# HGRN2 + band attention + MLP layer on 8 cores: a reordered HGRN2 loop, SiLU as sigmoid times x, and the final norm inside the MLP's last block

## The chip, the cores and the metric

The kernel runs on 8 cores of one Trainium2 chip, the same program on each. Each core computes 1,024 output tokens of one of four sequences (its "own" tokens) and reads the 1,024 tokens before them as history. The time is the device time of the slowest core in microseconds (us). The cores exchange nothing.

## What is computed (the reference, cut)

One layer: RMSNorm, one wide projection, two branches (an HGRN2 recurrence and a banded attention), a gated merge, an output projection, then a squared-ReLU MLP and a last RMSNorm. The change touches the recurrence branch and the last norm.

```python
f = jax.nn.sigmoid(hf);  g = lb + (1.0 - lb) * f        # forget gate
log_g = jnp.log(g);      kk = 1.0 - g
q = jax.nn.silu(hq) * (HG_DK ** -0.5)
# per 64-token chunk: b = cumsum(log_g)
#   o = (q*exp(b)) @ S + causal(q*exp(b) . kk*exp(-b)) @ v
#   S = exp(b_last) * S + (kk * exp(b_last - b))^T v
o = rms_norm(o, hg_norm_w) * jax.nn.silu(hg)
...
h = h + mixer_block(...)
u = rms_norm(h, norm_mlp_w)
h = h + jnp.square(jax.nn.relu(u @ w_up)) @ w_down
return rms_norm(h, norm_final_w)
```

## The kernel before

A small scheduler class holds one instruction list for each engine. `S.op` and `S.group` append work to an engine's list in the order in which the Python code runs, and put waits for earlier work in front of it (registers like `R["kh"]` say who reads and writes what; `excl` is a PSUM bank). So the order of the calls **is** the order in each engine's queue, and an instruction that waits holds everything behind it on that engine. All matrix work is recorded at L258 (matmul) and L262 (transpose), ACT work at L273, DVE work at L278 to L303, weight loads at L241.

The program runs in stages with a barrier between them: norm and transpose of 16 tiles; the HGRN2 loop; attention; merge; output projection; norm; MLP; final norm.

**The HGRN2 loop** (L623 to L652) has 32 iterations n: 8 heads, and for each 4 blocks of 512 tokens. Blocks 0 and 1 are history (they only need the state), blocks 2 and 3 are own tokens (they also need q, the output gate and the output). An iteration's pieces are:

- `load_qfg(n)`: on PE the projection q (own blocks only) and f, 16 matmuls of 512 columns each; on ACT Silu for q and two Sigmoids for f.
- `load_g(n)`: own blocks only, projection g and its Silu. `load_v(n)`: projection v and an ACT copy to `b_vT`.
- `elem_rest(n)`: the elementwise chain DVE scale, ACT Ln, DVE scan (a running sum), ACT Exp twice, DVE `b_kT`, `b_qT` (own), `b_kh`.
- `tr_part(n)`: 8 PE transposes of `b_kh` and `b_vT` into bank 3, and an ACT copy to `b_tok`.
- `u_part(n)`: 8 small matmuls (the chunk updates), for own blocks 4 more and a DVE mask; then 8 dependent DVE steps of the state; then an ACT cast of the states to bf16 (8 of them for an own block, 1 for block 1, none for block 0).
- `o_part(n)`: own blocks, 12 small matmuls into bank 7, and two ACT reads of it.
- `ms_part(n)`: own blocks, one PE matmul (a mean of squares), ACT Ln and Exp, two DVE products: the head norm and the gate.

Before, iteration n issues: `elem_rest(n)`, `ms_part(n-1)`, `load_qfg(n+1)`, `tr_part(n)`, `load_g(n+1)`, `u_part(n)`, `load_v(n+1)`, `o_part(n)`. So on PE the q and f projections of the next block stand between the start of a block's elementwise chain and its transposes, g between the transposes and the updates, and v between the updates and the output.

**The MLP** (L888 to L902) runs over 16 blocks of the hidden width. For each of 8 token tiles `emit_down_tt` issues 16 down matmuls into banks 4 to 7 and 4 DVE additions into the residual `hres`; between them `emit_up_unit` issues the next block's up projection. In the last block there is no up projection. The down group of a tile takes all four banks at once, so it waits for all four additions of the tile before. **The final norm** (L906 to L925) comes after a barrier: for each tile ACT Square with a sum, ACT Sqrt, DVE reciprocal, one DVE pass of 2,048 columns, and a store from the SP queue.

Of the kernel before, what the change touches and what calls it, by code (L numbers as in the profile page):

```python
# [320 lines left out]
def build_nc():  # L321
# [48 lines left out]
    with ExitStack() as es:  # L370
# [146 lines left out]
        f_sg2 = [f_sg, A.alloc([512], F32)]  # L517
        R["sg0"], R["sg1"] = S.reg("sg0"), S.reg("sg1")
# [14 lines left out]
        def load_qfg(n):  # L533
            h, blk = its[n]
            own = blk >= 2
            if own:
                pe_proj(n, 0, 0)
                S.op("act", ACTV(f_sq, B[0], AF.Silu), excl=[BR[0]], writes=[R["sq"]])
# [4 lines left out]
        def load_g(n):  # L543
            h, blk = its[n]
            if blk >= 2:
                pe_proj(n, 3, 0)
                S.op("act", ACTV(f_sg2[n % 2], B[0], AF.Silu), excl=[BR[0]], writes=[R["sg%d" % (n % 2)]])
# [5 lines left out]
        def elem_rest(n):  # L553
# [9 lines left out]
            if own:  # L563
                S.op("dve", STT(b_qT, f_sq, QS, f_eb, ALU.mult, ALU.mult), reads=[R["sq"], R["eb"]], writes=[R["qT"]])
# [4 lines left out]
        def ms_part(n):  # L569
# [6 lines left out]
            S.op("dve", STT(yaT[:, h, t0:t0 + 512], f_oT, hgw[:, 0:1], f_sg2[n % 2], ALU.mult, ALU.mult),  # L576
                 reads=[R["oT"], R["sg%d" % (n % 2)]] + CONS, writes=[R_ya], waw=False)
# [7 lines left out]
        def u_part(n):  # L585
# [9 lines left out]
            if own:  # L595
                fns = [MM(B[4][:, j * 128:(j + 1) * 128], b_kT[:, j * 128:(j + 1) * 128], b_qT[:, j * 128:(j + 1) * 128]) for j in range(4)]
                S.group("pe", fns, reads=[R["kT"], R["qT"]], excl=[BR[4]])
# [6 lines left out]
            if own:  # L604
# [4 lines left out]
        def o_part(n):  # L609
# [3 lines left out]
            for j in range(4):  # L613
                oc = B[7][:, j * 128:(j + 1) * 128]
                fns.append(MM(oc, b_tok[:, 4 + j, :], b_As[:, j * 128:(j + 1) * 128], True, False))
                for c in (2 * j, 2 * j + 1):
                    sprev = Sb[1 - par][:, 8, :] if c == 0 else Sb[par][:, c, :]
                    fns.append(MM(B[7][:, c * 64:(c + 1) * 64], sprev, b_qT[:, c * 64:(c + 1) * 64], False, c == 2 * j + 1))
            S.group("pe", fns, reads=[RSb[0], RSb[1], R["qT"], R["tok"], R["As"]], excl=[BR[7]])
# [3 lines left out]
        if RUN_P1:  # L623
# [3 lines left out]
            load_v(0)  # L627
            for n in range(NI):
                h, blk = its[n]
                own = blk >= 2  # L630
                if blk == 0:
                    S.op("dve", MEMSET(Sring[1][:, 8, :], 0.0), writes=[R["S"]])
                elem_rest(n)
                if n >= 1 and its[n - 1][1] >= 2:
                    ms_part(n - 1)
                if n + 1 < NI:
                    load_qfg(n + 1)
                tr_part(n)
                if n + 1 < NI:
                    load_g(n + 1)  # L640
                u_part(n)
                if n + 1 < NI:
                    load_v(n + 1)
# [243 lines left out]

        if RUN_P6:  # L888
# [4 lines left out]
            for fb in range(16):  # L893
                sb = ws.get()
                sa = ws.get() if fb + 1 < 16 else None
                for tt in range(8):
                    emit_down_tt(fb, tt, sb)
                    if sa is not None:
                        emit_up_unit(fb + 1, tt, sa)
                ws.release(sb)  # L900
                if sa is not None:
                    ws.release(sa)  # L902
        A.pop()
        phase_barrier()
# [84 lines left out]
```

How the kernel before makes its waits and increments, by code:

```python
    def _waits(self, eng, reads, writes, excl, waw):  # L55
        need = {}
        def add(tok, same_ok):
            key, sem, val, teng = tok
            if teng == eng and not same_ok:
                return
            if self.seen[eng].get(key, 0) >= val:
                return
            if key in need and need[key][1] >= val:
                return
            need[key] = (sem, val)
        for r in reads:
            for t in r.w.values():
                add(t, True)
        for w in writes:
            if waw:
                for t in w.w.values():
                    add(t, True)
            for t in w.r.values():
                add(t, True)
        for x in excl:
            for t in x.w.values():
                add(t, True)
            for t in x.r.values():
                add(t, True)
        for key, (sem, val) in need.items():
            self.seen[eng][key] = val
            self.streams[eng].append(lambda e, sem=sem, val=val: e.wait_ge(sem, val))
# [36 lines left out]
    def dma(self, q, fn, reads=(), writes=(), waw=True):  # L121
        i = self.dq_rr[q]
        self.dq_rr[q] = (i + 1) % self.NDQ
        slot = self.dq[q][i]
        (key, sem) = slot[0]
        if slot[1] > 0 and self.seen[q].get(key, 0) < 16 * slot[1]:
            v = 16 * slot[1]
            self.seen[q][key] = v
            self.streams[q].append(lambda e, sem=sem, v=v: e.wait_ge(sem, v))
        self._waits(q, reads, writes, (), waw)
        slot[1] += 1
        val = 16 * slot[1]
```

## Time and profile before

| | |
|---|---|
| median of 3 runs | 2790.57 us (2789.99 to 2924.56) |
| profiled execution | 2794.93 us; span of its slowest core, core 3, 2793.2 us |
| spans of the 8 cores | 2764.1 to 2793.2 us |
| PE busy | 2229.0 us (80%) |
| DVE busy | 985.0 us (35%) |
| ACT busy | 723.9 us (26%), of it 100 table loads, 128.3 us |
| POOL busy | 140.6 us (5%) |
| chain that ended last | PE 66%, ACT 10%, DVE 9%, DMA 7%, issue 6% |

PE's busy time is the time that its matmuls take at the clock granted then; a matmul at half the clock is busy twice as long. "Idle before" is the time in which an engine stood still ahead of a group of instructions, with what released it. All times are from the start of core 3's span.

### The profile page before, as it was taken

Reading aid. Unit: us, or ns where it says so; the run is one execution under the profiler, and the core shown is the slowest. Engines: PE = TensorE matmul, PEld = TensorE weight load, DVE = VectorE, ACT = ScalarE, POOL = GpSimd, SP = SyncE. Lnnn points to the kernel's source line nnn. Section 1 sums busy time; section 2 is a strip of 40 time slices with the busy share of each in tenths; the row PEclk is TensorE's granted clock in tenths of the full one; section 3 lists DMA queues with packets and bytes.
Section 4 is the critical chain, followed back from the end, with each engine's and each line's share of the span. In section 5 each row is a group of like instructions: output and inputs, shape, how many; then the busy total and the mean of one; then the engine's idle time right before and its main releaser. Section 6 shows DMA issues by size and latency. Waiting matters only on the chain.

```text
span 2793.2 us, 33042 instructions; the slowest of 8 cores (2764.1 to 2793.2 us)
## 1 busy us (share of the span) xinstructions
PE 2229.0 (80%) x12368; PEld 1094.3 (39%) x12368; DVE 985.0 (35%) x1755; ACT 723.9 (26%) x1142; POOL 140.6 (5%) x252
## 2 busy tenths in 40 slices
PE   1287777777688888988696878699999999999971
PEld 1243333333455555533242333444444444444420
DVE  2334444444332242211111112344444444444434
ACT  3455666656332343300010000400000000000002
POOL 2000000000000100000000000000000000000000
PEclk8698998989778877898898989799999999999996
DMA  9703333322532242223606294235434553345203
GB/s 180 151 1 31 31 31 30 31 23 23 84 31 24 24 54 31 31 35 56 88 4 91 48 193 76 45 52 90 70 61 64 89 88 62 61 78 88 47 1 135
DMA packets 195916, 169.92 MB, mean 61 GB/s; under 512 B 117680, under 2 KB 183216, under 8 KB 191408
## 3 DMA queue, kind: packets, MB, share of 16 engines
q0 software_dynamic: 190144, 130.03, 36.3%
q1 hardware_dynamic: 5616, 37.79, 3.9%
q8 instruction: 101, 1.65, 0.2%
q14 instruction: 55, 0.45, 0.1%
HBM read 289.44 MB, written 8.39 MB: 107 GB/s over the span
## 4 chain that ended last, share of the span: by engine, by line
PE 66%; ACT 10%; DVE 9%; DMA 7%; issue 6%; POOL 0%; DVEq 0%; ACTq 0%; SPq 0%; POOLq 0%
PE bank L258 64%; ACT arena L273 8%; DMA arena<-w_b 4%; DVE arena L287 4%; PE bank L262 2%; DVE arena L283 2%; ACT L273 2%; DMA arena<-xw 2%; DVE arena L278 1%; DMA arena<-w_out 1%; DVE arena L291 1%; DVE arena L295 0%; DVEq L84 0%; POOL arena L241 0%; ACTq L84 0%
## 5 line engine op out<-in xcount | busy, mean ns | idle before, releaser
L258 PE MATMUL bank<-arena 128*128 128x512 bf16 (+4 forms) x11664 | 2145.2, 347 | 318.1 <-ACT arena L273 104.1
L258 PEld LDWEIGHTS bank<-arena 128*128 128x128 bf16 (+1 forms) x11664 | 1017.3, 102 | 1435.5 <-issue 538.9
L283 DVE TENSOR_TENSOR arena<-arena,bank 128x512 f32<-128x512 f32 x608 | 417.8, 687 | 847.0 <-PE bank L258 804.7
L273 ACT ACTIVATE arena<-bank 128x512 f32<-128x512 f32 (+2 forms) x440 | 276.0, 635 | 1508.3 <-PE bank L258 1430.0
L273 ACT ACTIVATE arena<-arena 128x512 f32<-128x512 f32 (+6 forms) x362 | 229.7, 651 | 470.2 <-DVE arena L299 211.7
L262 PE MATMUL bank<-arena 128*128 128x128 f32 (+1 forms) x704 | 85.5, 286 | 193.9 <-DVE arena L278 155.6
L283 DVE TENSOR_TENSOR arena<-arena 128x512 bf16<-128x512 f32 (+3 forms) x209 | 142.7, 689 | 169.6 <-ACT arena L273 157.7
L262 PEld LDWEIGHTS bank<-arena 128*128 128x128 f32 (+1 forms) x704 | 77.3, 142 | 210.8 <-issue 210.8
L273 ACT ACT_TABLE_LOAD x100 | 128.3, 1283 | 43.8 <-PE bank L258 25.5
L241 POOL DMA_DIRECT2D arena<-w_in x64 | 76.0, 1200 | 1210.4 <-PE bank L258 1158.6
L287 DVE SCALAR_TENSOR_TENSOR arena<-arena,bank 128x128 f32<-128x128 f32 x256 | 88.6, 346 | 83.0 <-PE bank L258 59.0
L273 ACT ACTIVATE arena<-bank,arena 128x256 bf16<-128x256 f32 (+3 forms) x208 | 106.3, 511 | 39.6 <-PE bank L262 37.3
L287 DVE SCALAR_TENSOR_TENSOR arena<-bank,arena 128x384 f32<-128x384 f32 x128 | 69.8, 556 | 115.9 <-PE bank L258 111.6
L278 DVE TENSOR_SCALAR arena<-bank,arena 128x64 bf16<-128x64 f32 (+1 forms) x176 | 72.4, 411 | 41.1 <-PE bank L262 23.4
L287 DVE SCALAR_TENSOR_TENSOR arena<-arena 128x512 bf16<-128x512 f32 (+1 forms) x72 | 64.5, 915 | 47.9 <-ACT arena L273 43.0
L291 DVE TENSOR_TENSOR_SCAN arena<-arena 128x512 f32<-128x512 f32 x32 | 39.2, 1225 | 119.6 <-ACT arena L273 119.6
L303 DVE CAST arena<-bank 128x512 bf16<-128x512 f32 x16 | 11.1, 692 | 136.6 <-PE bank L258 136.6
L241 POOL DMA_DIRECT2D arena<-w_down x16 | 12.0, 753 | 818.1 <-PE bank L258 763.5
L295 DVE RECIPROCAL arena<-arena 128x1 f32<-128x1 f32 (+1 forms) x34 | 5.6, 166 | 114.5 <-ACT arena L273 114.3
L283 DVE TENSOR_TENSOR arena<-bank,arena 128x512 bf16<-128x512 f32 x16 | 11.1, 691 | 71.0 <-PE bank L258 71.0
L278 DVE TENSOR_SCALAR arena<-arena 128x2048 f32<-128x2048 f32 (+1 forms) x26 | 31.8, 1223 | 5.8 <-DVE arena L295 2.8
L295 DVE RECIPROCAL arena<-bank 128x1 f32<-128x1 f32 x128 | 21.0, 164 | 32.4 <-PE bank L258 31.8
(14 smaller groups left out, 81.0 us busy)
## 6 DMA issues: line engine op xcount, KB each, us to landing
arena<-w_up POOLq DMA_DIRECT2D x16, 2048.0 KB, 26.1
arena<-w_down POOLq DMA_DIRECT2D x16, 2048.0 KB, 17.0
arena<-w_in POOLq DMA_DIRECT2D x56, 512.0 KB, 20.0
arena<-xw SPq DMA_DIRECT2D x24, 1024.0 KB, 16.1
arena<-w_in POOLq DMA_DIRECT2D x8, 2048.0 KB, 18.4
arena<-w_out POOLq DMA_DIRECT2D x4, 2048.0 KB, 44.4
out<-arena SPq DMA_DIRECT2D x8, 1024.0 KB, 3.9
arena<-w_a POOLq DMA_DIRECT2D x4, 1024.0 KB, 31.3
```

The lines of the kernel that those rows point to most:

```text
L241: self.S.dma("pool", lambda e, o=o, i=i: e.dma_start(out=o, in_=i), writes=[reg], waw=False)
L258: return lambda e: e.matmul(out, lhsT=lhsT, rhs=rhs, start=start, stop=stop)
L262: return lambda e: e.transpose(out=out, in_=in_, identity=ident)
L273: return lambda e: e.activation(out=out, in_=in_, func=func, **kw)
L278: return lambda e: e.tensor_scalar(out=out, in0=in0, scalar1=s1, scalar2=None, op0=op0)
L283: return lambda e: e.tensor_tensor(out=out, in0=in0, in1=in1, op=op)
L287: return lambda e: e.scalar_tensor_tensor(out=out, in0=in0, scalar=scalar, in1=in1, op0=op0, op1=op1)
L291: return lambda e: e.tensor_tensor_scan(out=out, data0=d0, data1=d1, initial=0.0, op0=ALU.mult, op1=ALU.add)
L295: return lambda e: e.reciprocal(out=out, in_=in_)
L303: return lambda e: e.tensor_copy(out=out, in_=in_)
```

## The change

Three edits. (1) The HGRN2 loop is reordered: the elementwise chain of block 0 is issued ahead of the loop, and iteration n issues `tr_part(n)`, `load_qfg(n+1)`, `u_part(n)` without the cast, `load_g(n+1)`, `load_v(n+1)`, the cast (`cast_part(n)`), `ms_part(n-1)`, `elem_rest(n+1)`, `o_part(n)`. `b_qT` gets a second buffer and the gate a third, for the longer lives. (2) Each Silu becomes an ACT Sigmoid and a DVE product with the PSUM bank. (3) The final norm is issued tile by tile in the last MLP block, in place in `hres`, its weight is loaded at the start of the MLP, and the barrier ahead of it is gone.

```diff
--- before.py
+++ after.py
@@ -514,8 +514,10 @@
         QS = 128.0 ** -0.5
         its = [(h, blk) for h in range(8) for blk in range(4)][:P1_NIT]
         hslot = {}
-        f_sg2 = [f_sg, A.alloc([512], F32)]
-        R["sg0"], R["sg1"] = S.reg("sg0"), S.reg("sg1")
+        f_sg2 = [f_sg, A.alloc([512], F32), A.alloc([512], F32)]
+        R["sg0"], R["sg1"], R["sg2"] = S.reg("sg0"), S.reg("sg1"), S.reg("sg2")
+        b_qT2 = [b_qT, A.alloc([512], BF16)]
+        R["qT0"], R["qT1"] = S.reg("qT0"), S.reg("qT1")
 
         def slot_of(n):
             h, blk = its[n]
@@ -535,7 +537,8 @@
             own = blk >= 2
             if own:
                 pe_proj(n, 0, 0)
-                S.op("act", ACTV(f_sq, B[0], AF.Silu), excl=[BR[0]], writes=[R["sq"]])
+                S.op("act", ACTV(f_sq, B[0], AF.Sigmoid), excl=[BR[0]], writes=[R["sq"]])
+                S.op("dve", TT(f_sq, f_sq, B[0], ALU.mult), reads=[R["sq"]], excl=[BR[0]], writes=[R["sq"]])
             pe_proj(n, 1, 1)
             S.op("act", ACTV(f_ga, B[1], AF.Sigmoid), excl=[BR[1]], writes=[R["ga"]])
             S.op("act", ACTV(f_sn, B[1], AF.Sigmoid, scale=-1.0), excl=[BR[1]], writes=[R["sn"]])
@@ -544,7 +547,9 @@
             h, blk = its[n]
             if blk >= 2:
                 pe_proj(n, 3, 0)
-                S.op("act", ACTV(f_sg2[n % 2], B[0], AF.Silu), excl=[BR[0]], writes=[R["sg%d" % (n % 2)]])
+                S.op("act", ACTV(f_sg2[n % 3], B[0], AF.Sigmoid), excl=[BR[0]], writes=[R["sg%d" % (n % 3)]])
+                S.op("dve", TT(f_sg2[n % 3], f_sg2[n % 3], B[0], ALU.mult), reads=[R["sg%d" % (n % 3)]], excl=[BR[0]],
+                     writes=[R["sg%d" % (n % 3)]])
 
         def load_v(n):
             pe_proj(n, 2, 2)
@@ -561,7 +566,7 @@
             S.op("act", ACTV(f_lg, f_bb, AF.Exp, scale=-1.0), reads=[R["bb"]], writes=[R["lg"]])
             S.op("dve", STT(b_kT, f_sn, omlh, f_lg, ALU.mult, ALU.mult), reads=[R["sn"], R["lg"]] + CONS, writes=[R["kT"]])
             if own:
-                S.op("dve", STT(b_qT, f_sq, QS, f_eb, ALU.mult, ALU.mult), reads=[R["sq"], R["eb"]], writes=[R["qT"]])
+                S.op("dve", STT(b_qT2[n % 2], f_sq, QS, f_eb, ALU.mult, ALU.mult), reads=[R["sq"], R["eb"]], writes=[R["qT%d" % (n % 2)]])
             eb3 = f_eb.rearrange("p (c t) -> p c t", t=64)
             S.op("dve", TT(b_kh.rearrange("p (c t) -> p c t", t=64), b_kT.rearrange("p (c t) -> p c t", t=64),
                            eb3[:, :, 63:64].broadcast_to([128, 8, 64]), ALU.mult), reads=[R["kT"], R["eb"]], writes=[R["kh"]])
@@ -573,8 +578,8 @@
             S.op("act", ACTV(f_os, f_os, AF.Exp, scale=-0.5), reads=[R["os"]], writes=[R["os"]])
             S.op("dve", TT(f_oT, f_oT, f_os, ALU.mult), reads=[R["oT"], R["os"]], writes=[R["oT"]])
             t0 = (blk - 2) * 512
-            S.op("dve", STT(yaT[:, h, t0:t0 + 512], f_oT, hgw[:, 0:1], f_sg2[n % 2], ALU.mult, ALU.mult),
-                 reads=[R["oT"], R["sg%d" % (n % 2)]] + CONS, writes=[R_ya], waw=False)
+            S.op("dve", STT(yaT[:, h, t0:t0 + 512], f_oT, hgw[:, 0:1], f_sg2[n % 3], ALU.mult, ALU.mult),
+                 reads=[R["oT"], R["sg%d" % (n % 3)]] + CONS, writes=[R_ya], waw=False)
 
         def tr_part(n):
             fns = [TR(BTb[:, j * 128:(j + 1) * 128], b_kh[:, j * 128:(j + 1) * 128], ident_b) for j in range(4)]
@@ -593,15 +598,19 @@
                 fns.append(MM(B[5 + hh][:, j * 128:(j + 1) * 128], b_tok[rows, j, :], b_tok[rows, 4 + j, :]))
             S.group("pe", fns, reads=[R["tok"]], excl=[BR[5], BR[6]])
             if own:
-                fns = [MM(B[4][:, j * 128:(j + 1) * 128], b_kT[:, j * 128:(j + 1) * 128], b_qT[:, j * 128:(j + 1) * 128]) for j in range(4)]
-                S.group("pe", fns, reads=[R["kT"], R["qT"]], excl=[BR[4]])
+                fns = [MM(B[4][:, j * 128:(j + 1) * 128], b_kT[:, j * 128:(j + 1) * 128], b_qT2[n % 2][:, j * 128:(j + 1) * 128]) for j in range(4)]
+                S.group("pe", fns, reads=[R["kT"], R["qT%d" % (n % 2)]], excl=[BR[4]])
                 S.op("dve", TT(b_As, B[4], maskA, ALU.mult), reads=CONS, excl=[BR[4]], writes=[R["As"]])
             for c in range(8):
                 ub = B[5 + c % 2][:, (c // 2) * 128:(c // 2 + 1) * 128]
                 sin = Sring[1 - par][:, 8, :] if c == 0 else Sring[par][:, c, :]
                 S.op("dve", STT(Sring[par][:, c + 1, :], sin, f_eb[:, c * 64 + 63:c * 64 + 64], ub, ALU.mult, ALU.add),
                      reads=[R["S"], R["eb"]], writes=[R["S"]], excl=[BR[5 + c % 2]])
-            if own:
+
+        def cast_part(n):
+            h, blk = its[n]
+            par = blk % 2
+            if blk >= 2:
                 S.op("act", ACTV(Sb[par][:, 1:9, :], Sring[par][:, 1:9, :], AF.Copy), reads=[R["S"]], writes=[RSb[par]], waw=False)
             elif blk == 1:
                 S.op("act", ACTV(Sb[par][:, 8, :], Sring[par][:, 8, :], AF.Copy), reads=[R["S"]], writes=[RSb[par]], waw=False)
@@ -615,8 +624,8 @@
                 fns.append(MM(oc, b_tok[:, 4 + j, :], b_As[:, j * 128:(j + 1) * 128], True, False))
                 for c in (2 * j, 2 * j + 1):
                     sprev = Sb[1 - par][:, 8, :] if c == 0 else Sb[par][:, c, :]
-                    fns.append(MM(B[7][:, c * 64:(c + 1) * 64], sprev, b_qT[:, c * 64:(c + 1) * 64], False, c == 2 * j + 1))
-            S.group("pe", fns, reads=[RSb[0], RSb[1], R["qT"], R["tok"], R["As"]], excl=[BR[7]])
+                    fns.append(MM(B[7][:, c * 64:(c + 1) * 64], sprev, b_qT2[n % 2][:, c * 64:(c + 1) * 64], False, c == 2 * j + 1))
+            S.group("pe", fns, reads=[RSb[0], RSb[1], R["qT%d" % (n % 2)], R["tok"], R["As"]], excl=[BR[7]])
             S.op("act", ACTV(f_oT, B[7], AF.Copy), excl=[BR[7]], writes=[R["oT"]])
             S.op("act", ACTV(b_os, B[7], AF.Square), excl=[BR[7]], writes=[R["os"]])
 
@@ -625,22 +634,25 @@
             load_qfg(0)
             load_g(0)
             load_v(0)
+            S.op("dve", MEMSET(Sring[1][:, 8, :], 0.0), writes=[R["S"]])
+            elem_rest(0)
             for n in range(NI):
                 h, blk = its[n]
                 own = blk >= 2
-                if blk == 0:
-                    S.op("dve", MEMSET(Sring[1][:, 8, :], 0.0), writes=[R["S"]])
-                elem_rest(n)
+                if blk == 0 and n > 0:
+                    S.op("dve", MEMSET(Sring[1][:, 8, :], 0.0), reads=[RSb[1]], writes=[R["S"]])
+                tr_part(n)
+                if n + 1 < NI:
+                    load_qfg(n + 1)
+                u_part(n)
+                if n + 1 < NI:
+                    load_g(n + 1)
+                    load_v(n + 1)
+                cast_part(n)
                 if n >= 1 and its[n - 1][1] >= 2:
                     ms_part(n - 1)
                 if n + 1 < NI:
-                    load_qfg(n + 1)
-                tr_part(n)
-                if n + 1 < NI:
-                    load_g(n + 1)
-                u_part(n)
-                if n + 1 < NI:
-                    load_v(n + 1)
+                    elem_rest(n + 1)
                 if own:
                     o_part(n)
                 if blk == 3 and n >= 1:
@@ -885,6 +897,24 @@
                 hv = hres[:, tt, cg * 512:(cg + 1) * 512]
                 S.op("dve", TT(hv, hv, B[4 + cg], ALU.add), reads=[R_h[tt]], excl=[BR[4 + cg]], writes=[R_h[tt]])
 
+        wrep = A.alloc([2048], F32)
+        junk = A.alloc([2048], BF16)
+        ssq = A.alloc([8], F32)
+        sd = A.alloc([8], F32)
+        rstd = A.alloc([8], F32)
+        R7 = {n: S.reg(n) for n in ["wrep", "nr"]}
+        S.dma("sp", DMA(wrep, wfin_d), reads=[PH], writes=[R7["wrep"]])
+        S.op("dve", MEMSET(ssq, 0.0), reads=[PH], writes=[R7["nr"]])
+
+        def emit_final(tt):
+            S.op("act", ACTV(junk, hres[:, tt, :], AF.Square, accum=ssq[:, tt:tt + 1]), reads=[R_h[tt], PH], writes=[R7["nr"]])
+            S.op("act", ACTV(sd[:, tt:tt + 1], ssq[:, tt:tt + 1], AF.Sqrt, bias=eps_c[:, 0:1], scale=1.0 / 2048.0),
+                 reads=[R7["nr"]] + CONS, writes=[R7["nr"]])
+            S.op("dve", RECIP(rstd[:, tt:tt + 1], sd[:, tt:tt + 1]), reads=[R7["nr"]], writes=[R7["nr"]])
+            S.op("dve", STT(hres[:, tt, :], hres[:, tt, :], rstd[:, tt:tt + 1], wrep, ALU.mult, ALU.mult),
+                 reads=[R_h[tt], R7["nr"], R7["wrep"]], writes=[R_h[tt]])
+            S.dma("sp", DMA(out_d[tt * 128:(tt + 1) * 128, :], hres[:, tt, :]), reads=[R_h[tt]])
+
         if RUN_P6:
             sa = ws.get()
             for un in range(8):
@@ -897,31 +927,14 @@
                     emit_down_tt(fb, tt, sb)
                     if sa is not None:
                         emit_up_unit(fb + 1, tt, sa)
+                    else:
+                        emit_final(tt)
                 ws.release(sb)
                 if sa is not None:
                     ws.release(sa)
-        A.pop()
-        phase_barrier()
-
-        A.push()
-        wrep = A.at(H_off, [2048], F32)
-        ost = [A.at(H_off + 8192 * (1 + i), [2048], F32) for i in range(2)]
-        junk = A.at(H_off + 8192 * 3, [2048], BF16)
-        ssq = A.alloc([8], F32)
-        sd = A.alloc([8], F32)
-        rstd = A.alloc([8], F32)
-        R7 = {n: S.reg(n) for n in ["wrep", "o0", "o1", "nr"]}
-        S.dma("sp", DMA(wrep, wfin_d), reads=[PH], writes=[R7["wrep"]])
-        S.op("dve", MEMSET(ssq, 0.0), reads=[PH], writes=[R7["nr"], R7["o0"], R7["o1"]])
-        for tt in range(8):
-            u = tt % 2
-            S.op("act", ACTV(junk, hres[:, tt, :], AF.Square, accum=ssq[:, tt:tt + 1]), reads=[R_h[tt], PH], writes=[R7["nr"]])
-            S.op("act", ACTV(sd[:, tt:tt + 1], ssq[:, tt:tt + 1], AF.Sqrt, bias=eps_c[:, 0:1], scale=1.0 / 2048.0),
-                 reads=[R7["nr"]] + CONS, writes=[R7["nr"]])
-            S.op("dve", RECIP(rstd[:, tt:tt + 1], sd[:, tt:tt + 1]), reads=[R7["nr"]], writes=[R7["nr"]])
-            S.op("dve", STT(ost[u], hres[:, tt, :], rstd[:, tt:tt + 1], wrep, ALU.mult, ALU.mult),
-                 reads=[R_h[tt], R7["nr"], R7["wrep"]], writes=[R7["o%d" % u]])
-            S.dma("sp", DMA(out_d[tt * 128:(tt + 1) * 128, :], ost[u]), reads=[R7["o%d" % u]])
+        else:
+            for tt in range(8):
+                emit_final(tt)
         A.pop()
         S.finish()
         S.replay()
```

## Rows read from the trace of the kernel before

**Rows 1.** Windows by stage: length, busy us by engine, clock, DMA share, GB/s.

```profile
161.80:722.70 560.90, 424.90 (x2276) 190.80 (x2274) 228.71 (x455) 336.30 (x434) 34.94 (x29) 0.88 0.32 28
...
2680.80:2744.20 63.40, 36.67 (x128) 13.90 (x128) 21.94 (x33) 0.00 (x0) 0.00 (x0) 0.86 0.00 0
2744.20:2793.20 49.00, 0.00 (x0) 0.00 (x0) 20.24 (x19) 18.38 (x24) 0.00 (x0) 0.50 0.48 193
```

**Rows 2.** PE groups in the HGRN2 stage: busy us, mean ns, idle before, releaser.

```profile
L258 PE MATMUL bank<-arena 128*128 128x512 bf16 x1508 | 379.4, 413 | 30.2 <-ACT arena L273 30.1
L262 PE MATMUL bank<-arena 128*128 128x128 bf16 x256 | 21.3, 231 | 38.3 <-DVE arena L283 33.0 <-ACT arena L273 5.3
L258 PE MATMUL bank<-arena 128*128 128x128 bf16 x128 | 16.3, 230 | 27.3 <-ACT arena L273 27.3
L258 PE MATMUL bank<-arena 64*128 64x128 bf16 x256 | 14.9, 244 | 36.6 <-ACT arena L273 36.6
```

**Rows 3.** The scan of the HGRN2 loop: count, min/median/max ns, first and last start.

```profile
L291 DVE TENSOR_TENSOR_SCAN arena<-arena x32: 1224/1225/1227, 161.8 to 702.3; 128x512 f32<-128x512 f32 x32
```

**Rows 4.** Timeline of PE in head 3: start, us, operation, idle before it.

```profile
391.50 14.41 PE L258 MATMUL bank<-arena 128*128 128x512 bf16 x72
406.79 0.61 PE L262 MATMUL bank<-arena 128*128 128x128 bf16 x8 [0.87 <-DVE arena L283]
408.09 7.72 PE L258 MATMUL bank<-arena 128*128 128x512 bf16 x44 [0.70 <-ACT arena L273]
```

**Rows 5.** Timeline of ACT around the same chain.

```profile
399.38 0.58 ACT L273 ACTIVATE arena<-bank 128x512 bf16<-128x512 f32 x1
399.97 1.28 ACT L273 ACT_TABLE_LOAD   x1
401.27 0.63 ACT L273 ACTIVATE arena<-arena 128x512 f32<-128x512 f32 x1
403.32 1.15 ACT L273 ACTIVATE arena<-arena 128x512 f32<-128x512 f32 x2 [1.42 <-DVE arena L291]
...
417.01 1.06 ACT L273 ACTIVATE arena<-arena 128x1024 bf16<-128x1024 f32 x1 [3.34 <-DVE arena L287]
...
424.74 0.67 ACT L273 ACTIVATE arena<-bank,arena 128x512 f32<-128x512 f32 x1
```

**Rows 6.** Timeline of DVE around the same chain.

```profile
404.57 1.35 DVE L287 SCALAR_TENSOR_TENSOR arena<-arena 128x512 bf16<-128x512 f32 x2 [1.35 <-ACT arena L273]
405.84 0.69 DVE L283 TENSOR_TENSOR arena<-arena 128x512 bf16<-128x512 bf16 x1
...
432.13 0.69 DVE L283 TENSOR_TENSOR arena<-bank,arena 128x512 bf16<-128x512 f32 x1 [3.79 <-PE bank L258]
432.74 3.50 DVE L287 SCALAR_TENSOR_TENSOR arena<-arena,bank 128x128 f32<-128x128 f32 x8
...
437.62 0.44 DVE L279 TENSOR_SCALAR arena<-arena 128x512 f32<-128x512 f32 x1
```

**Rows 7.** Timeline, last HGRN2 iteration: the transposes with nothing left ahead of them.

```profile
706.93 1.01 PE L262 MATMUL bank<-arena 128*128 128x128 bf16 x8 [5.98 <-DVE arena L283]
```

**Rows 8.** Windows of three stretches in which PE starts again after a wait.

```profile
378.30:381.90 3.60, 3.60 (x16) 1.47 (x17) 2.26 (x7) 0.00 (x0) 0.00 (x0) 0.50 0.02 5
420.47:426.30 5.83, 5.83 (x14) 2.03 (x15) 2.59 (x4) 4.03 (x6) 0.47 (x1) 0.50 0.94 76
2710.60:2716.60 6.00, 6.00 (x15) 2.14 (x16) 0.00 (x0) 0.00 (x0) 0.00 (x0) 0.50 0.00 0
```

**Rows 9.** Page, section 5: the table loads of ACT.

```profile
L273 ACT ACT_TABLE_LOAD x100 | 128.3, 1283 | 43.8 <-PE bank L258 25.5
```

**Rows 10.** Timeline of the last MLP block and of the final norm.

```profile
2684.57 3.06 DVE L283 TENSOR_TENSOR arena<-arena,bank 128x512 f32<-128x512 f32 x4 [3.87 <-PE bank L258]
...
2751.72 1.91 ACT L273 ACTIVATE arena<-arena 128x2048 bf16<-128x2048 f32 x1 [4.76 <-DVE arena L287]
...
2754.49 2.35 DVE L287 SCALAR_TENSOR_TENSOR arena<-arena 128x2048 f32<-128x2048 f32 x1
```

## Prediction

> **What bounds the kernel now.** I first read the table of windows by stage. The HGRN2 loop takes 560.9 us of the 2793.2 us span, and PE is busy for 424.9 us of it at a mean granted clock of 0.88. The last MLP block takes 63.4 us and the final norm 49.0 us with PE idle [rows 1]. Those three stretches are all that the change touches. The other stages keep their code and 2120 us.
>
> Then I read PE's groups in the loop for the idle time ahead of them. It sums to 132.3 us: 30.2 ahead of projections, 38.3 ahead of the transposes, 27.3 ahead of the 12 output matmuls, 36.6 ahead of the chunk updates [rows 2]. That is 4.1 us for each of 32 iterations. The scans stand at 161.8 to 702.3 us, so an iteration lasts 540.5/31 = 17.4 us and a head 70 us [rows 3].
>
> Last the timelines, for how PE is covered. In head 3 PE runs g, the updates and v of block 2 and q and f of block 3 in one piece, 72 matmuls in 14.41 us, and the transposes behind it wait only 0.87 us [rows 4]. Meanwhile ACT and DVE walk block 2's elementwise chain: copy of v at 399.38, table load, Ln at 401.27, scan, two Exp, three DVE products that end at 405.84 + 0.69 = 406.53; transposes at 406.79 [rows 4 to 6]. So q and f hide this chain. In the very last iteration nothing is left to hide it, and the transposes wait 5.98 us [rows 7].
>
> **The reordering.** In the new order PE's list reads: transposes(n), q and f(n+1), updates(n), g(n+1), v(n+1), norm matmul(n-1), output(n), transposes(n+1). On ACT, Ln of n+1 stands behind the copy of v(n+1), the cast of n and, where the block before was own, the norm's Ln and Exp; on DVE its scale stands behind the norm's two products. All that can start only when v(n+1) ends. PE then has only some 0.9 us of small matmuls before transposes(n+1), which need the chain's last product. The cover is gone, and I walk the four blocks of a head.
>
> PE's pieces at full clock: a projection is 3.45 us (14.41 less 0.6 for 8 updates, over 4), updates plus scores 0.8 (7.72 less two projections), transposes 0.6 [rows 4]. Bursts: block 0: 0.6 + 3.45 + 0.6 + 3.45 = 8.1; block 1, with q and g: 15.0; block 2: 15.2; block 3: 0.6 + 3.45 + 0.8 + 3.45 = 8.3. Sum 46.6.
>
> The wait from the end of v to the next transposes, with 0.1 for a handover (the size of the gaps between adjacent rows):
> - The chain from Ln to transposes is 406.79 - 401.27 = 5.5 when the next block is own, 4.85 without the q product (half of 1.35) [rows 4 to 6].
> - After block 1: 0.1 + copy 0.58 + small cast + table load 1.3 + 5.5 = 7.8. The small cast (128 columns) I take at 0.3, between 0 and the 1.06 of the big one [rows 5].
> - After block 2: 0.1 + 0.58 + cast 1.06 + 1.3 + 5.5 = 8.6.
> - After block 0 the norm of the head before comes first: 0.1 + 0.58 + load 1.28 + Ln 0.67 + Exp 0.63 + 0.1, two products 0.69 + 0.70 + 0.1, scale 0.44 + 0.1, then 4.85 = 10.3 [rows 5, 6].
> - After block 3 the same, and the cast waits for mask 0.69 and the eight steps 3.50, which end 0.95 after v: 11.6.
>
> Sum 38.3 a head, against 16.5 (132.3/8) of waits now.
>
> **The clock.** Where PE starts again after a wait, the granted clock is 0.50 (the 1.2 GHz level) for 3.60, 5.83 and 6.00 us, mean 5.1, and matmuls take twice their time there [rows 8]. Each of the four waits is now 8 us or more, so I charge every restart half of 5.1, 2.6 us: 10.4 a head. Bounds: 1.8 (half of 3.60) and 3.0 (half of 6.00).
>
> A head then takes 46.6 + 38.3 + 10.4 = 95.3 us, eight take 762. The edges: the first transposes come 4.1 us after the first scan (4.85 less the 0.73 from Ln to scan), at 165.9. Iteration 0 has no norm part, -3.3. Of the last period (8.3 + 11.6 + 2.6 = 22.5) only its end is left, 15.8 as now (706.93 to 722.70) plus 1.3 for the Ln and Exp of the norm ahead of the output [rows 1, 5, 7]. The stage ends at 165.9 + 762.4 - 22.5 - 3.3 + 17.1 = 919.6, now 722.7: **+197 us**.
>
> What the new order removes is counted in this walk. The updates no longer wait for the copy of the transposes (q or f lies between), and the output matmuls no longer wait for the cast with v done long before. Those two groups are worth 36.6 + 27.3 at most.
>
> **SiLU.** Four table loads of an own iteration become two: 32 loads less at 1.283 us, 41 us of ACT [rows 9]. DVE gets 32 products of 128x512 from PSUM at 0.69 (the masking product is the nearest), 22 us [rows 6]. Both fall while PE runs f, g or v, so on the new path they are worth 0. The load that stays is the one on the chain. Were v's cover gone they would cost at most +22 and gain at most -41. The load ends at 401.25 and Ln starts at 401.27, so nothing else lies between [rows 5]. The Trainium skill ("ScalarE: Activation LUTs", What ACT_TABLE_LOAD costs) adds a drain of some 1.38 us to each switch; by it the 32 switches that stay on the chain would cost 44 us more and the time would be near 3000, but the trace shows no such gap.
>
> **The final norm.** In the last block PE's 16 matmuls wait for the four additions (3.06 us), and the additions of the next tile now stand on DVE behind this tile's reciprocal and 2,048-column pass. From Square to the pass is 2754.49 - 2751.72 = 2.77, the pass 2.35, handovers 0.1: 5.2 us [rows 10]. PE's 3.6 us hides under that at full clock. A tile takes 5.3 + 3.06 = 8.4. At the low level the matmuls take 6.9 and a tile 10.1. The clock of this block is 0.86 now [rows 1], so I take 9.0. Tile 0's additions end at 2687.6 [rows 10]. The last tile's end 7 x 9.0 later at 2750.6, the norm ends at 2755.8, and the last store takes what it takes now: 4.7 (2793.2 less 2751.6 + 7 x 5.27). Span end 2760.5, **-33 us**, with ends -37 (8.4) and -25 (10.1). The early load of the norm weight and the missing barrier are in that. The weight's 1 MB on SP at the start of the MLP has 900 us to land.
>
> **Sum.** +197 - 33 = +164. Against its own span that is 2957, against the profiled execution 2959. That execution is 4.4 us above the median, so on the median I say 2790.6 + 164 = **2955**.
>
> **Rivals.**
> - *The clock stays low through the short bursts* of blocks 0 and 3. They would cost 16.4 more in place of 5.2, +11.2 a head: 3045. For it: four long waits a head, the short bursts between two of them. Against: in all three stretches the clock came back by 6.0 us [rows 8].
> - *The chain is half hidden*: norm part and cast don't stand ahead of it in effect, so the waits average some 6.5 in place of 9.6. 32 x 3.1 = 99 less: about 2856. Against: queues are in order in every row that I read.
> - *Faster*: the 94.0 us of PE waits that ACT releases [rows 2] disappear and the transposes wait as little as now. 2790.6 - 94 - 33 = 2664. Its place is the wait between v(n+1) and transposes(n+1). It decides from (132.3 + 33)/32 = 5.2 us on: below that average the change gains. For it: the updates' wait is real and the new order does put q and f in it. Against: even with nothing ahead of it the chain is 5.5 long and the last iteration shows 5.98 uncovered [rows 7].
> - *The fused norm gives nothing*, because the additions queue behind it as long as PE's clock is low: 0 for -33, 2988. This lies in my range.
> - *No change*: the lost cover and the removed waits cancel, 2735 to 2846.
>
> **Chances.** Forecast, with the fourth rival in it, 0.83; low clock 0.05; half hidden 0.05; no change 0.03; faster 0.04. Two per cent, 56 us, is about what can be told from no change here. Faster 0.04, same 0.03, slower 0.93. The range: restarts at 1.8 or 3.0 give -26 or +13, the 32 waits 0.5 off each way 16, the tail -4 or +8, and its failing +33: 2909 to 3017; I say 2900 to 3015.
>
> **What would show it.** The loop's length near 757 us and its 32 scans about 24 us apart; the idle ahead of the transposes (L262) some 290 us, nearly all released by DVE, and that ahead of the updates near 0; ACT's table loads 68 in place of 100; the clock of the stage below 0.88; the end of the additions to the end of the span about 10 us. It is wrong if the transposes wait less than 5 us on average, or if PE finds work between v and the transposes that I have not seen.

## The result

The changed kernel takes 2927.3 us (median), the kernel before 2791.2 us in the same comparison: ratio **1.0486**, 95% interval 1.0474 to 1.0497, slower by 136 us. I had said 2955, range 2900 to 3015, and slower with 0.93. The profiled execution took 2931.55 us, its slowest core 2929.7 us, so the difference of the two profiles, 136.5 us, is the measured one, and the two traces can be laid side by side. In some executions of most kernels here the cores of one die or of both ran at a lower clock and the time was some 4 to 12% longer; the ratios and the single executions below leave these out.

The windows by stage of the kernel after: the HGRN2 loop, and the end of the span from the first tile's additions of the last MLP block on (columns as in [rows 1]).

```profile
160.90:894.80 733.90, 434.61 (x2288) 201.65 (x2289) 252.16 (x487) 299.17 (x402) 33.18 (x29) 0.79 0.25 21
2861.00:2929.70 68.70, 33.08 (x112) 12.36 (x112) 39.20 (x45) 18.38 (x24) 0.00 (x0) 0.81 0.30 122
```

The loop went from 560.9 to 733.9 us, **+173.0**. The end went from 105.6 us (2687.6 to 2793.2) to 68.7, **-36.9**. The rest of the program moved by 0.4 us. The clock of the loop fell from 0.88 to 0.79.

PE's groups in the loop after, against [rows 2], and the scans against [rows 3]:

```profile
L258 PE MATMUL bank<-arena 128*128 128x512 bf16 x1519 | 385.2, 416 | 0.0
L262 PE MATMUL bank<-arena 128*128 128x128 bf16 x256 | 32.4, 306 | 245.6 <-DVE arena L283 196.3 <-DVE arena L299 49.3
L258 PE MATMUL bank<-arena 128*128 128x128 bf16 x128 | 15.8, 225 | 48.5 <-ACT arena L273 48.5
L258 PE MATMUL bank<-arena 64*128 64x128 bf16 x256 | 12.9, 221 | 1.3 <-ACT arena L273 1.3
```

```profile
L291 DVE TENSOR_TENSOR_SCAN arena<-arena x32: 1224/1225/1227, 160.9 to 872.4; 128x512 f32<-128x512 f32 x32
```

The 30.2 us of waiting ahead of projections and the 36.6 ahead of the updates are gone, as the reordering promises. In their place the transposes wait 245.6 us instead of 38.3, nearly all of it released by DVE, and the output 48.5 instead of 27.3. All waits together: 295.4 against 132.3 us. An iteration lasts 711.5/31 = 23.0 us, a head 92.

The timeline of PE over one head (start, us, operation, idle before it). The rows of L262 are the transposes of blocks 3, 0, 1 and 2:

```profile
508.39 1.01 PE L262 MATMUL bank<-arena 128*128 128x128 bf16 x8 [5.84 <-DVE arena L283]
...
523.40 0.62 PE L258 MATMUL bank<-arena 128*128 128x128 bf16 x12 [3.95 <-ACT arena L273]
531.07 1.01 PE L262 MATMUL bank<-arena 128*128 128x128 bf16 x8 [7.05 <-DVE arena L299]
...
551.33 1.01 PE L262 MATMUL bank<-arena 128*128 128x128 bf16 x8 [10.50 <-DVE arena L283]
552.14 15.75 PE L258 MATMUL bank<-arena 128*128 128x512 bf16 x72
575.60 1.01 PE L262 MATMUL bank<-arena 128*128 128x128 bf16 x8 [7.71 <-DVE arena L283]
576.40 15.79 PE L258 MATMUL bank<-arena 128*128 128x512 bf16 x76
594.09 0.62 PE L258 MATMUL bank<-arena 128*128 128x128 bf16 x12 [1.89 <-ACT arena L273]
```

PE works through a burst of projections and updates and then waits: 5.84, 7.05, 10.50 and 7.71 us ahead of the transposes. Blocks 2 and 3 have their output in the gap, with another 1.89 and 3.95 us ahead of it. And ACT and DVE in the longest of these gaps, after block 0:

```profile
540.71 0.60 ACT L273 ACTIVATE arena<-bank 128x512 bf16<-128x512 f32 x1 [1.32 <-PE bank L258]
541.33 1.28 ACT L273 ACT_TABLE_LOAD   x1
542.62 0.69 ACT L273 ACTIVATE arena<-bank,arena 128x512 f32<-128x512 f32 x1
543.40 0.63 ACT L273 ACTIVATE arena<-arena 128x512 f32<-128x512 f32 x1
546.23 0.63 ACT L273 ACTIVATE arena<-arena 128x512 f32<-128x512 f32 x1 [2.20 <-DVE arena L279]
548.28 1.15 ACT L273 ACTIVATE arena<-arena 128x512 f32<-128x512 f32 x2 [1.42 <-DVE arena L291]
```

```profile
544.13 0.69 DVE L283 TENSOR_TENSOR arena<-arena 128x512 f32<-128x512 f32 x1 [3.46 <-ACT arena L273]
544.92 0.75 DVE L287 SCALAR_TENSOR_TENSOR arena<-arena 128x512 bf16<-128x512 f32 x1
545.59 0.54 DVE L279 TENSOR_SCALAR arena<-arena 128x512 f32<-128x512 f32 x1
546.96 1.23 DVE L291 TENSOR_TENSOR_SCAN arena<-arena 128x512 f32<-128x512 f32 x1 [0.82 <-ACT arena L273]
549.53 0.75 DVE L287 SCALAR_TENSOR_TENSOR arena<-arena 128x512 bf16<-128x512 f32 x1 [1.34 <-ACT arena L273]
550.38 0.69 DVE L283 TENSOR_TENSOR arena<-arena 128x512 bf16<-128x512 bf16 x1
```

Read the two as one chain, each step waiting for the one before: copy of v, table load, the norm's Ln and Exp, two products, the scale, Ln, scan, two Exp, two products, transposes at 551.33. It is what the prediction walked, 10.3 us there and 10.50 here. The table loads of the page fell from 100 to 68, with 1283 ns each as before.

### The profile page after: what moved, and what is told of

The parts are those of the page before. It is cut to its first block, busy times and chain, and to the rows that moved or that the text cites. A ratio compares the mean times of both kernels' runs of the same rounds, so it can differ in the third digit from the quotient of the medians.

```text
span 2929.7 us, 33002 instructions; the slowest of 8 cores (2893.7 to 2929.7 us)
## 1 busy us (share of the span) xinstructions
PE 2233.9 (76%) x12368; PEld 1102.7 (38%) x12368; DVE 1009.4 (34%) x1786; ACT 687.1 (23%) x1110; POOL 138.3 (5%) x252
## 4 chain that ended last, share of the span: by engine, by line
PE 71%; DVE 9%; ACT 8%; DMA 7%; issue 5%; POOL 0%; DVEq 0%; ACTq 0%; SPq 0%; POOLq 0%
PE bank L258 68%; ACT arena L273 6%; DMA arena<-w_b 4%; PE bank L262 3%; DVE arena L287 3%; DVE arena L283 3%; DVE arena L278 1%; ACT L273 1%; DMA arena<-xw 1%; DVE arena L291 1%; DMA arena<-w_out 1%; DVE arena L295 0%; DVEq L84 0%; DVE arena L279 0%; POOL arena L241 0%
## 5 line engine op out<-in xcount | busy, mean ns | idle before, releaser
L283 DVE TENSOR_TENSOR arena<-arena,bank 128x512 f32<-128x512 f32 x640 | 440.4, 688 | 944.4 <-PE bank L258 769.8
L262 PE MATMUL bank<-arena 128*128 128x128 f32 (+1 forms) x704 | 95.8, 312 | 402.3 <-DVE arena L283 196.3
L262 PEld LDWEIGHTS bank<-arena 128*128 128x128 f32 (+1 forms) x704 | 85.0, 154 | 414.0 <-issue 414.0
L273 ACT ACT_TABLE_LOAD x68 | 87.2, 1283 | 138.8 <-PE bank L258 130.8
```

The costliest lines, as they stand in the source:

```text
L262: return lambda e: e.transpose(out=out, in_=in_, identity=ident)
L273: return lambda e: e.activation(out=out, in_=in_, func=func, **kw)
L283: return lambda e: e.tensor_tensor(out=out, in0=in0, in1=in1, op=op)
```

## The experiments

Each comparison is with runs of the kernel before on the same chip. "After" stands for the changed kernel.

**1. One edit at a time.** First the reordering alone, with Silu and the separate final norm put back:

```diff
-                S.op("act", ACTV(f_sq, B[0], AF.Sigmoid), ...)
-                S.op("dve", TT(f_sq, f_sq, B[0], ALU.mult), ...)
+                S.op("act", ACTV(f_sq, B[0], AF.Silu), ...)
...
```

> The kernel before with the reordered loop alone (Silu and the separate final norm stay). Theory (cover lost): PE's idle ahead of the transposes is near the 245.6 us of the changed kernel, the loop stage near 734 us in place of 560.9, and the time near 2791 + 173 = 2964 us, with the second table loads of the own blocks hidden under the f, g and v projections. Rival A (the table loads matter in the new order): the stage is 20 to 40 us longer than 734. Rival B (SiLU's DVE products are what delays the chain): the stage is clearly shorter than 734, 715 us or less.

Measured: ratio 1.0657 (1.0600 to 1.0715), 2791 x 0.0657 = +183 us. The loop's scans go from 162.6 to 876.1, 713.5 us, against 711.5 in after. PE's groups:

```profile
L262 PE MATMUL bank<-arena 128*128 128x128 bf16 x256 | 32.3, 306 | 245.5 <-DVE arena L283 196.2 <-DVE arena L299 49.3
L258 PE MATMUL bank<-arena 128*128 128x128 bf16 x128 | 15.8, 225 | 48.5 <-ACT arena L273 48.5
```

The theory holds: the whole loss is in the reordering, with the same waits ahead of transposes and output to 0.1 us as in after. Neither rival holds: 32 table loads more and 32 DVE products less make 2 us of the loop together. (The ratios of this run, of the next and of the whole change leave 14 us for the split in the new order, 2791 x (0.0657 - 0.0121 - 0.0486), with intervals of 16 and 13 us on the first two.)

**2. The final norm alone**, on the kernel before:

> The kernel before with the final norm moved into the last MLP block, nothing else. Theory: the whole of the -36.9 us that the end of the span shows (105.6 to 68.7 us after the first tile's additions): 2754. Rival: a part of it came from elsewhere; -25 or less.

Measured: 0.9879 (0.9831 to 0.9927), -34 us, with an interval of 13 us either way. That interval alone does not tell -36.9 from the rival's -25. The traces do. In this run the first tile's additions start at 2678.90 and end at 2682.0, and the span ends at 2752.0:

```profile
2678.90 3.06 DVE L283 TENSOR_TENSOR arena<-arena,bank 128x512 f32<-128x512 f32 x4 [3.87 <-PE bank L258]
```

The end lasts 70.0 us against 105.6 in before, so -35.6, and the loop is the same (540.4 us from first to last scan, before 540.5). The theory holds. The trace of after shows how a tile goes now (DVE):

```profile
2857.97 3.06 DVE L283 TENSOR_TENSOR arena<-arena,bank 128x512 f32<-128x512 f32 x4 [3.87 <-PE bank L258]
...
2866.59 3.06 DVE L283 TENSOR_TENSOR arena<-arena,bank 128x512 f32<-128x512 f32 x4 [0.27 <-PE bank L258]
...
2872.51 2.35 DVE L287 SCALAR_TENSOR_TENSOR arena<-arena 128x2048 f32<-128x2048 f32 x1
2874.83 3.06 DVE L283 TENSOR_TENSOR arena<-arena,bank 128x512 f32<-128x512 f32 x4
...
2916.77 3.06 DVE L283 TENSOR_TENSOR arena<-arena,bank 128x512 f32<-128x512 f32 x4
```

Additions at 2866.59, then at 2874.83: 8.2 us for this tile, and 58.8/7 = 8.4 on average from 2857.97 to 2916.77. PE's 16 matmuls of a tile take 3.61 to 5.30 us and lie, but for a few tenths, under the norm's 5.2.

**3. The SiLU split alone**, on the kernel before, then q's and the gate's alone:

> The kernel before with Silu split into Sigmoid and a DVE product, nothing else. Theory: 32 table loads less (41 us of ACT), but where PE waits in the old loop the loads that go were not ahead of it, so 0 to -12 us: about 2785. Rival A: all removed loads were on the path, -41: 2750. Rival B: the 32 products delay DVE's chain, +22: 2813.

> The kernel before with only q's Silu split into Sigmoid and a DVE product; the gate's Silu stays on ACT. Both together had cost 39 us in the old loop. Theory (the bank): g's projection uses the bank that q's product reads; in the old order that product stands on DVE behind the three products of the chain, so PE waits up to 1.5 us ahead of g, and behind a wait of 2 us this makes the clock fall. Then q's split alone costs 25 to 45 us: about 2827. Rival (the gate's product, ahead of the mask and the eight state steps on DVE, delays the output): q's split alone costs less than 10 us.

> The kernel before with only the gate's Silu split; q's Silu stays on ACT. Theory (the bank is q's product): no new wait ahead of a projection, one table load less for 16 iterations, cast and output some 0.7 us later: within 10 us of 2792. Rival (the gate's product on DVE): 25 to 45 us slower.

Measured: both 1.0139 (1.0119 to 1.0159), q 1.0057 (1.0035 to 1.0078), gate 1.0088 (1.0060 to 1.0116): +39, +16 and +25 us. From first to last scan the loop takes 582.2, 556.9 and 560.4 us against 540.5: +41.7, +16.4 and +19.9. So 41 us less ACT work makes the old loop slower, beyond my rival's +22, and the two halves nearly add up. My bank theory had 25 to 45 us for q and less than 10 for the gate; it missed both. What it names is there, in the groups of q's split:

```profile
L258 PE MATMUL bank<-arena 128*128 128x512 bf16 x1458 | 372.0, 417 | 34.4 <-ACT arena L273 21.4 <-DVE arena L283 12.8
```

12.8 us of PE's waits ahead of projections are now released by DVE, where [rows 2] has none: the bank of g is free only when q's product is through, and that product queues behind the chain's. Of q's +16.4 us, 9.1 are waits of PE, and 7.3 are longer busy time of the same 2243 matmuls (428.45 against 421.14 us). The gate's split has no such wait ahead of projections. There the product stands on DVE ahead of the mask and the eight state steps:

```profile
420.69 9.32 PE L258 MATMUL bank<-arena 128*128 128x512 bf16 x43 [0.70 <-ACT arena L273]
...
426.00 0.60 ACT L273 ACTIVATE arena<-bank 128x512 f32<-128x512 f32 x1 [1.94 <-PE bank L258]
426.70 0.69 DVE L283 TENSOR_TENSOR arena<-arena,bank 128x512 f32<-128x512 f32 x1 [7.57 <-ACT arena L273]
427.31 0.68 DVE L283 TENSOR_TENSOR arena<-bank,arena 128x512 bf16<-128x512 f32 x1
427.91 3.50 DVE L287 SCALAR_TENSOR_TENSOR arena<-arena,bank 128x128 f32<-128x128 f32 x8
...
432.81 0.62 PE L258 MATMUL bank<-arena 128*128 128x128 bf16 x12 [2.79 <-ACT arena L273]
```

The same output in before, where g starts at 408.09 [rows 4]:

```profile
418.33 0.62 PE L258 MATMUL bank<-arena 128*128 128x128 bf16 x12 [2.51 <-ACT arena L273]
```

The mask follows the product at 427.31 and the output comes 432.81 - 420.69 = 12.1 us after g's start, in before 418.33 - 408.09 = 10.2. Of these 1.9 us the queue on DVE gives only 0.3 (waits of 2.79 and 2.51 us ahead of the output). The other 1.6 are PE's burst, 9.32 us for 7.72: its granted clock is 0.82 here and 1.00 in before, and the transposes ahead of it waited 1.81 us here and 0.87 in before. Over the whole loop I did not separate clock and waits for the gate, and what makes its transposes wait longer stays open.

**4. The chain ahead of g and v.** In after, one line moved:

```diff
                 u_part(n)
+                if n + 1 < NI:
+                    elem_rest(n + 1)
                 if n + 1 < NI:
                     load_g(n + 1)
                     load_v(n + 1)
                 cast_part(n)
                 ...
-                if n + 1 < NI:
-                    elem_rest(n + 1)
```

> The changed kernel with the elementwise chain of block n+1 issued right behind the updates of n, ahead of g and v, and the norm part behind the cast as before. Theory (the chain waits for v's copy, cast and norm in the queues): it now starts some 5 us after f; walked, the waits fall from 10.5, 7.8, 8.6, 11.7 us to about 7, 4.4, 4.4, 7.5, 15 us a head, 122 in all: about 2805 us, PE idle ahead of the transposes near 130 us. Rival (the clock, not the chain, sets the loss): time within 30 us of 2927.

Measured: 1.0122 (1.0102 to 1.0143), +34 against before and so 102 us faster than after, where I had 122. The groups:

```profile
L262 PE MATMUL bank<-arena 128*128 128x128 bf16 x256 | 32.0, 303 | 95.8 <-ACT arena L273 74.5 <-DVE arena L283 21.3
L258 PE MATMUL bank<-arena 128*128 128x128 bf16 x128 | 21.1, 257 | 109.9 <-ACT arena L273 109.9
```

The transposes' wait falls by 150 us, more than the 116 expected, but the output's rises from 48.5 to 109.9: the cast of the states now stands on ACT behind the chain. The clock rival is out. The scans go from 158.8 to 773.2, 614.4 us: the place of the chain in the queues is worth 97 of the loop's 173 us. PE's waits are still 210 us in all, 78 more than the 132.3 of before, and the loop is 74 us longer than there (614.4 against 540.5).

**5. The chain's product not waited for.** The transposes read a constant tile, so this kernel leaves out the dependence of the states on the chain:

> The changed kernel with the transposes reading a constant tile instead of b_kh, so PE's transposes wait for v's copy alone; the states are then computed from the constant. Everything else runs. Theory (the wait for the chain's last product is the loss): the 245.6 us of idle ahead of the transposes fall below 60; part of it comes back where the scores of own blocks wait for kT and qT and where the projections wait for their bank; net -120 to -240, about 2750. Rival (ACT and DVE as a whole are the bound, so that the wait only moves): less than -60, above 2867.

Measured (one execution): 2746.5 us, 181 less than after, inside the theory's range. The groups:

```profile
L258 PE MATMUL bank<-arena 128*128 128x512 bf16 x1520 | 375.0, 407 | 28.7 <-DVE arena L283 22.3 <-DMA arena<-w_in 3.6 <-ACT arena L273 2.8
L262 PE MATMUL bank<-arena 128*128 128x128 bf16 x248 | 20.0, 226 | 11.9 <-ACT arena L273 11.9
L258 PE MATMUL bank<-arena 128*128 128x128 bf16 x128 | 16.8, 232 | 47.3 <-ACT arena L273 47.3
L258 PE MATMUL bank<-arena 64*128 64x128 bf16 x256 | 13.3, 224 | 50.6 <-ACT arena L273 50.6
```

233.7 us of wait go at the transposes, and 77 come back, 28.7 ahead of projections and 49.3 ahead of the updates, which now wait for the copy on ACT (less 1.2 at the output). The scans go from 159.3 to 689.9: the loop gives all of the 181 us, 157 of them as waits, the rest at a higher granted clock (0.92 for 0.80 between first and last scan).

**6. PE kept busy in the waits.** After, with matmuls that nobody reads behind each output:

```diff
                 if own:
                     o_part(n)
+                if n + 1 < NI:
+                    S.group("pe", [MM(B[1], fl[:, 0, 0:128], fu[:, 0, ft:ft + 512]) for _ in range(NFILL[blk])], ...)
```

> The changed kernel with idle matmuls of 128x512 on PE behind each block's output (44, 32, 24, 28 of them for blocks 0 to 3, 5.2 to 9.5 us at full clock, shorter than the wait that follows), into the f bank, which nobody reads then. They compute nothing that is used. Theory: the chain's waits stay, but PE's clock does not fall in them, so the restarts cost nothing: (438 - 373)/32 = 2.0 us each, 65 us in all: about 2862. Rival A (the restart costs are small): above 2910. Rival B (the filler itself delays the transposes): slower than 2927.

Measured (one execution): 2884.9 us, 42 less than after; clock of the loop:

```profile
162.40:850.00 687.60, 603.57 (x3224) 279.11 (x3289) 253.44 (x488) 299.20 (x402) 33.16 (x29) 0.96 0.26 22
```

The clock rises from 0.79 to 0.96, and the loop's 31 steps shrink from 711.5 to 664.6 us (scans at 162.4 and 827.0), 1.5 us each. So the low clock behind the waits is a real cost of 42 to 47 us, between rival A, a time above 2910, and the 65 of the theory. It may be somewhat more, since the filler itself ends after the chain behind block 3, where the next transposes have no wait at all. It is about a quarter of the loop's +173.

**7. The norm part behind the chain.** `ms_part(n - 1)` after `elem_rest(n + 1)`:

> The changed kernel with the norm part of block n-1 issued behind the elementwise chain of n+1 instead of ahead of it. Theory: Ln 0.67, Exp 0.63, two products 1.44 and handovers leave the wait after blocks 0 and 3, about 3.0 us each, 48 us in all: 2879. Rival (the output of block 3 now waits for the norm's Ln behind the chain, and holds the transposes): after block 3 nothing is gained, 24 us in all: 2903.

Measured (one execution): 2880.1 us, 47 less than after; expected 48. The transposes wait 171.4 us (245.6 - 74.2), the output 70.7 (48.5 + 22.2). So the output does wait longer, as the rival says, but it holds nothing up. After block 3:

```profile
597.95 1.01 PE L258 MATMUL bank<-arena 128*128 128x128 bf16 x12 [7.03 <-ACT arena L273]
598.91 1.01 PE L262 MATMUL bank<-arena 128*128 128x128 bf16 x8
```

The gap from v to these transposes is 7.03 + 0.96 = 8.0 us, in after 11.6; after block 0 it went from 10.5 to 6.9. Both gaps shrink by 3.6 us, where the rival had nothing after block 3. The rival is out.

**8. Two blocks ahead.** If the loss is missing cover, more cover must bring more than the old loop had. q and f are projected two blocks ahead; q, f, exp and k tiles are doubled:

```diff
                 tr_part(n)
-                if n + 1 < NI:
-                    load_qfg(n + 1)
+                if n + 2 < NI:
+                    proj_qf(n + 2)
+                if prev:
+                    ms_pe(n - 1)
+                if n + 1 < NI:
+                    elem_rest(n + 1)
+                if prev:
+                    ms_part(n - 1)
+                if n + 2 < NI:
+                    act_qf(n + 2)
                 u_part(n)
...
```

> The changed kernel with the q and f projections issued two blocks ahead instead of one, so that on PE q and f of n+2, the updates, g and v of n+1 and the output of n all lie beside the elementwise chain of n+1, which starts as soon as the transposes of n are issued. q, f, exp and k tiles are doubled for that. Theory (the loss and most of what the old loop waits is missing cover of this chain): PE needs 47 us a head at full clock, ACT about 37; a head takes 52 to 58 us in place of 92.2, the loop near 450 us, the time near 2927 - 290 = 2640. Rival A (the granted clock stays low in this loop whatever the waits): a head near 75, about 2790. Rival B (ACT's queue becomes the bound in the blocks without q): a head near 65, about 2710.

Measured: 0.9715 (0.9695 to 0.9734), about 2716 us: faster than both, but not the 2640 of the theory. A head takes some 64 us, which is rival B's number, but not its reason: ACT is busy 295 of 510 us. The output of block 3 waits 5.5 to 7.2 us for the cast, as the state steps queue on DVE behind the chain. The next version moves them:

> The kernel with q and f two blocks ahead, and two orders changed: on DVE the mask and the eight state steps of n stand between the scan and the three products of n+1 instead of behind them, and v is issued ahead of g. In the first version PE waits 5.49 us ahead of the output of an own block, for the cast, and 2.42 us ahead of g for its bank. Theory (the state steps are late because they queue behind the chain): the cast comes some 3 us earlier in each iteration, a head takes 54 to 59 us in place of 63.7, the time near 2716 - 60 = 2656. Rival (the steps then delay the chain by the 4.2 us that they take, and the transposes wait instead): within 15 us of 2716.

Measured: 0.9669 (0.9647 to 0.9691), 2708.8 us. From first to last scan the loop went from 488.0 to 484.4 us, so some 4 us are gained in the loop and 7 to 13 us in all, where 60 were expected: the rival's number, but not its reason, for the transposes wait 17.9 us in all and waited 20.5. The outputs wait 51.5 us for 66.2, the projections 36.8 for 20.0. In the median the step from the scan of block 0 to that of block 1 fell from 16.4 to 13.4 us and that from block 1 to 2 from 15.4 to 14.8, but that from block 2 to 3 grew from 17.0 to 20.6: g, issued in iteration 1, now waits 2.66 us for its bank, behind q's product. The last version puts q's product first there:

> The second two-ahead version with one more order: in block 1, where both q of the block after next and the gate of the next block need one bank, q's Sigmoid and product stand ahead of the chain's three products instead of behind them. Theory: PE's waits ahead of the gate projection, 30.9 us in all, 2.7 to 2.9 us a head at the longest, go, and the step from block 1 to block 2 falls from 20.5 us by about 2.5: 20 us in all, near 2688. Rival (the products of the chain are then late and the transposes wait by as much): within 6 us of 2708.

Measured: **0.9625** (0.9611 to 0.9639), 2686.9 us, expected 2688. That the number fits so well is in part luck. The loop gained 15 of the 20 us: its waits for DVE ahead of projections fell from 30.9 to 16.2 us and did not go, and the step from block 2 to 3 fell from 20.6 to 18.7. The other 7 us lie outside the loop; the kernel before is 5.7 us faster on this chip too. The rival is out, since the transposes wait no longer than before. This best version has the loop in 469.4 us from first to last scan (540.5 in before):

```profile
L258 PE MATMUL bank<-arena 128*128 128x512 bf16 x1522 | 368.1, 401 | 22.5 <-DVE arena L283 16.2 <-DVE arena L299 3.7 <-ACT arena L273 2.6
L262 PE MATMUL bank<-arena 128*128 128x128 bf16 x256 | 21.7, 233 | 17.8 <-DVE arena L283 14.2 <-ACT arena L273 3.7
L258 PE MATMUL bank<-arena 128*128 128x128 bf16 x128 | 17.6, 236 | 51.4 <-ACT arena L273 51.4
```

```profile
L291 DVE TENSOR_TENSOR_SCAN arena<-arena x32: 1224/1225/1226, 164.0 to 633.4; 128x512 f32<-128x512 f32 x32
```

The transposes wait 17.8 us in all. The largest wait left is that ahead of the outputs, 51.4 us, released by ACT.

## Why the prediction was right, and by how much off

- **What bounds the loop** (PE, and its cover of the chain): right. Experiment 1 puts the whole loss on the reordering. Experiments 4, 5 and 8 show that it lies in the place of the chain, with the low clock behind the waits as a quarter of it (experiment 6).
- **The waits.** Predicted 10.3, 7.8, 8.6 and 11.6 us after blocks 0 to 3, sum 38.3. Measured 10.50, 7.71, 1.89 + 0.62 + 5.84 = 8.35 and 3.95 + 0.62 + 7.05 = 11.62, sum 38.2. Every term came from a row of before, but for the small cast, which I set at 0.3 between two bounds and which takes 301 ns in after. I had expected the transposes to wait some 290 us; they wait 245.6, and the 48.5 ahead of the outputs, which the walk did not list apart, make it 294.
- **The bursts.** 46.6 us a head at full clock; with the restarts I had 57.0, the trace gives 92.2 - 38.2 = 54.0.
- **The restarts.** This is the mis-sized term: bursts and restarts together are 3.0 us a head too large, 24 us in all, of an error of 28. I took half of 5.1 us of low clock for each restart. The windows of after from each restart to the rise of the clock (the clock is the third value from the end):

```profile
508.39:513.90 5.51, 5.51 (x20) 2.48 (x21) 0.00 (x0) 1.02 (x1) 0.00 (x0) 0.50 1.24 103
531.07:534.40 3.33, 3.33 (x14) 1.71 (x15) 0.00 (x0) 1.02 (x1) 0.00 (x0) 0.51 0.02 5
551.33:554.80 3.47, 3.47 (x15) 1.79 (x16) 0.00 (x0) 1.02 (x1) 0.00 (x0) 0.50 0.00 0
575.60:578.70 3.10, 3.10 (x14) 1.69 (x15) 0.00 (x0) 1.02 (x1) 0.00 (x0) 0.50 0.00 0
```

  Mean 3.85 us, so 1.9 and not 2.6; 4 x 0.7 = 2.8 us a head. Three stretches of before, picked from two stages, were too few. By experiment 6 a restart costs 1.5 us, less still.
- **The loop**: +197 said, +173 measured. Difference 24, as above.
- **SiLU**: 0 said for the new order. The loop with the split is 2 us shorter than without (711.5 against 713.5), so right. The ratios leave up to 14 us open there. In the old order the split cost +39, nearly twice the 22 us for which its products are busy, which I had taken as the most that they could cost: the bank that a product holds and the clock behind the new waits were not in that sum.
- **No drain behind a table load**: load at 541.33, Ln at 542.62, so 1.28 and nothing else, as in [rows 5].
- **The final norm**: -33 said, -36.9 measured. A tile takes 8.4 us and not 9.0, and 7 x 0.6 = 4.2. The granted clock at the end is 0.81, even below the 0.86 from which I chose 9.0, but PE's matmuls never took the 6.9 us of my low case: 5.30 at most, about as long as the norm's 5.2 that covers them. From the last additions to the end of the span it is 9.9 us, near the 10 said.
- **Rivals**: low clock through the short bursts did not come (the clock rose within 5.5 us, in the short bursts after 5.51 and 3.33). Half hidden: no, the gaps have the lengths walked. Faster: it needed waits of less than 5.2 us an iteration; they average 295.4/32 = 9.2.

## What to carry to other kernels

Count for each wait what the waiting engine still has in its queue between the producer's last input and the wait: here moving the transposes ahead of q and f took 3.45 to 6.9 us of matmuls out of the one gap that needed them, to close smaller waits elsewhere. If a chain of two other engines is as long as an iteration's matrix work, issue its input an iteration earlier rather than reorder inside one. An operation moved to a less busy engine is not free, even off the chain: it inherits that engine's queue, and the buffer that it reads is held until its turn.

## What was not expected of the hardware

The granted clock fell into step with the loop. In after every restart finds it at the 1.2 GHz level (0.50 and 0.51 in the four windows above; the eight transposes behind a wait take 1.01 us in every head, and 0.61 in [rows 4]), and it rises 3.1 to 5.5 us later, in the same place of each head. From the second head on the steps of 20.2, 23.9, 25.1 and 23.1 us between scans repeat to 0.1. The outputs in the gaps, after waits of 1.89 and 3.95 us, still ran at the full level: 0.62 us for twelve matmuls. With PE kept busy in the waits the same loop shows 0.96.
